# A feed-forward second product in seven block products, with its factors made at the gating, in a one-core decoder step

## The chip, the cores and the metric

The kernel runs on one core of a Trainium2 chip. The metric is device time in microseconds for one execution; the time before is the median of three runs, 1328.99 us (1328.46 to 1329.9). TensorE (PE) multiplies, VectorE (DVE) and ScalarE (ACT) work on tiles, GpSimd (POOL) hardly takes part in the stage told of here, SyncE (SP) issues all transfers. PEld stands for TensorE's weight loads.

## What is computed

One layer of a decoder for 1024 prompt tokens and 64 sample tokens, width 1024: normalisation, a combined projection, two kinds of gated linear recurrence over heads, an output projection with residual, and then the feed-forward part, which this change is about:

```
x = x + (silu(h @ w1) * (h @ w3)) @ w2        h = RMSNorm(x)
y = RMSNorm(x)
```

w1 and w3 are 1024 x 2816, w2 is 2816 x 1024, all in 32-bit floats. The result of `silu(..) * (..)` is called the hidden values.

## The kernel before

**Split numbers.** Every 32-bit matrix is split in two fp32r parts, hi and lo: ScalarE copies to hi, VectorE subtracts to get lo. A product is three matmuls (hi hi, hi lo, lo hi; the helper `three`, L2353 to L2355), or two where the stationary operand holds hi and lo side by side (`both`, L2360 and L2361, for the 64 sample rows).

**The groups (first and third matrix).** The 2816 hidden columns are worked off in 11 groups of 256 (GROUPS). The tokens are two pairs: pair 0 is the first 512 prompt tokens (blocks of 256), pair 1 the second 512 and the sample tokens (blocks of 288). For a group, w1 (w = 0) and w3 (w = 1) are each multiplied by seven block products (the Winograd form of Strassen's scheme) in place of eight: P1, P5, P6, P2, P7, P3, P4, each 4 x 3 matmuls for a pair, summed in four PSUM banks for each pair. Between products ScalarE copies a bank to another as its start value (`act_step`: `seed_e`, L1414; `seed_g`, L1433) and takes the silu of the four blocks C11, C22, C12, C21 (L1404); VectorE adds banks (L2193, L2198) and multiplies by the gate (L2188, L2203, and `dve_gate`, L2212). VectorE also makes the block sums of the next weight unit (`block_sums`, L1710 to L1715) and its lo parts (`block_lo`, L1724 and L1728), ScalarE its hi parts (`block_hi`, L1091 and L1093), a unit ahead of their use. A matmul waits for the lo parts by the count `wl_dve`.

**The order of the groups.** `N_SEQ` is 17 steps: pair 0 runs alone in steps 0 to 5 (LEAD = 6), both pairs in steps 6 to 10, pair 1 alone in steps 11 to 16. In the first six steps pair 1's normalisation, transposes and factors are made besides (`act_lead`, `dve_lead`, with `f_sums`, `f_lo_parts` L1694, `f_lo_sums` L1700). Pair 1 opens its banks (L2881) when the last factor is there. Steps 7 to 9 are a hardware loop. All engines work strictly in the order written here; every step is a list of the seven products, and each engine's part of a product is called in that order.

**SP's queue.** In each step SP issues the loads of the next step's two weight units (1 MB each, L671) and, when the group's four gate products are counted (`gat_dve`, four for a group), the store of the hidden block to memory (`store_gated`, L685): 512 KB for pair 0, 576 KB for pair 1. ScalarE's silu of C11 of the next group waits for that store (`g_st`).

**The second product.** Rounds r = 0 to 3: two halves of the prompt by two halves of w2's 1024 columns; in rounds 2 and 3 the sample rows too. A round has 11 units of w2 (256 x 512, loaded by `load_w2` L727, split by `w2_hi` L1527 and `w2_lo` L2267), and in rounds 0 and 2 the half's hidden values are loaded (`load_hidden` L718), split and kept in SBUF for two rounds. For each of 22 hidden tiles and each of four token tiles a `three` of 512 columns is summed in that tile's bank; `add_y` (L2290) adds the bank to the residual in `x2`, then come squares (L1566), the root, the last normalisation (L2304) and the store of a tile.

## Time and profile before

| | |
|---|---|
| median of three runs | 1328.99 us (1328.46 to 1329.9) |
| the profiled execution | 1329.68 us, span 1327.9 us |
| TensorE, matmuls | 1301.8 us busy (98%), 9464 |
| VectorE, ScalarE | 746.1 us (56%), 603.1 us (45%) |
| DMA | 153.18 MB, 115 GB/s over the span |
| granted TensorE clock | 0.997 in the mean |

The time of an execution is the span from the first to the last instruction and what lies around it. The profile gives each engine's busy time; a matmul's recorded duration overlaps its neighbours', so the rate of matmuls is read from the distance of their starts. A wait is put down to what ended it. Times in the trace are microseconds from the span's start: pair 0's first product begins at 588, pair 1's at 715, the second product at 1061, the end is at 1327.9.

### The profile page before, as it was taken

The numbers are of one execution on the slowest core, as the hardware profiler recorded it, in microseconds if no ns is written. First come the engines' busy times: TensorE is split into PE (matmuls) and PEld (weight loads), VectorE is DVE, ScalarE is ACT, GpSimd is POOL, SyncE is SP. The second block draws the span as 40 slices with busy tenths as digits, with TensorE's granted clock in tenths as the row PEclk, the third lists the DMA queues.
The fourth block names the chain that finished last, engine by engine and source line by source line (L and its number), as shares of the span: only waits on it lengthen the run. The fifth ranks groups of instructions, "written<-read, shape, count | busy, mean of one in ns | idle before, by whom it ended". The sixth has DMA issues, their size and how long they took to land.

```text
span 1327.9 us, 23054 instructions
## 1 busy us (share of the span) xinstructions
PE 1301.8 (98%) x9464; PEld 1185.0 (89%) x9464; DVE 746.1 (56%) x1081; ACT 603.1 (45%) x978; POOL 62.0 (5%) x105
## 2 busy tenths in 40 slices
PE   7999999999999999999999999999999999999998
PEld 6997899898887888999999999999999988888886
DVE  5333675756225776688897544455787753462223
ACT  5224545633226556558665344433555542452112
POOL 0000321000000320000000000000000000000000
PEclk9999999999999999999999999999999999999999
DMA  5622210534212114225233212121333485655221
GB/s 193 159 71 92 91 38 33 176 107 148 95 68 95 64 65 171 71 103 212 103 114 109 82 49 97 65 97 51 129 114 131 146 288 185 202 181 206 64 79 72
DMA packets 49228, 153.18 MB, mean 115 GB/s; under 512 B 3792, under 2 KB 17392, under 8 KB 40176
## 3 DMA queue, kind: packets, MB, share of 16 engines
q1 hardware_dynamic: 49136, 151.88, 33.2%
q8 instruction: 67, 1.10, 0.3%
q14 instruction: 25, 0.20, 0.1%
HBM read 126.90 MB, written 24.71 MB: 114 GB/s over the span
## 4 chain that ended last, share of the span: by engine, by line
PE 85%; DVE 7%; ACT 3%; DMA 2%; issue 2%; SPq 0%; DVEq 0%; ACTq 0%
PE ps L2353 25%; PE ps L2355 25%; PE ps L2354 25%; PE ps L2360 1%; PE ps L2361 1%; PE ps L2707 1%; PE ps L2703 1%; PE ps L2590 1%; PE ps L2690 1%; PE ps L2680 1%; DMA x_res<-gated_hidden 1%; ACT wb_b L1091 1%; DMA raw<-in_wstream_a 1%; PE ps L2668 1%; DVE wb_b L1724 0%
## 5 line engine op out<-in xcount | busy, mean ns | idle before, releaser
L2353 PE MATMUL ps<-f_hi,wb_a 128*128 128x256 f32 (+1 forms) x528 | 152.8, 289 | 3.2 <-ACT ps L1414 3.2
L2353 PE MATMUL ps<-h_hi,whi 128*128 128x320 f32 (+2 forms) x464 | 155.2, 334 | 0.5 <-DVE h_lo L1662 0.5
L2353 PE MATMUL ps<-f_hi,wb_b 128*128 128x256 f32 (+1 forms) x528 | 152.7, 289 | 2.2 <-ACT ps L1433 2.2
L2355 PE MATMUL ps<-f_hi,wb_b 128*128 128x256 f32 (+1 forms) x528 | 152.8, 289 | 0.0
L2355 PE MATMUL ps<-h_hi,wlo 128*128 128x320 f32 (+2 forms) x464 | 152.7, 329 | 0.0
L2355 PE MATMUL ps<-f_hi,wb_a 128*128 128x256 f32 (+1 forms) x528 | 152.7, 289 | 0.0
L2354 PE MATMUL ps<-h_lo,whi 128*128 128x320 f32 (+2 forms) x464 | 152.7, 329 | 0.0
L2354 PE MATMUL ps<-f_lo,wb_a 128*128 128x256 f32 (+1 forms) x528 | 152.5, 289 | 0.0
L2354 PE MATMUL ps<-f_lo,wb_b 128*128 128x256 f32 (+1 forms) x528 | 152.5, 289 | 0.0
L2353 PEld LDWEIGHTS ps<-f_hi,wb_a 128*128 128x128 f32 x528 | 100.1, 190 | 3.8 <-DVE wb_b L1728 2.6
L2353 PEld LDWEIGHTS ps<-f_hi,wb_b 128*128 128x128 f32 x528 | 100.1, 190 | 2.7 <-DVE wb_a L1728 1.5
L2355 PEld LDWEIGHTS ps<-f_hi,wb_b 128*128 128x128 f32 x528 | 100.1, 190 | 0.0
L2355 PEld LDWEIGHTS ps<-f_hi,wb_a 128*128 128x128 f32 x528 | 100.1, 190 | 0.0
L2354 PEld LDWEIGHTS ps<-f_lo,wb_a 128*128 128x128 f32 x528 | 100.1, 190 | 0.0
L2354 PEld LDWEIGHTS ps<-f_lo,wb_b 128*128 128x128 f32 x528 | 100.1, 190 | 0.0
L2353 PEld LDWEIGHTS ps<-h_hi,whi 128*128 128x128 f32 x464 | 87.3, 188 | 7.8 <-DVE h_lo L1662 0.7
L2355 PEld LDWEIGHTS ps<-h_hi,wlo 128*128 128x128 f32 x464 | 87.2, 188 | 7.1
L2354 PEld LDWEIGHTS ps<-h_lo,whi 128*128 128x128 f32 x464 | 87.3, 188 | 6.4
L1724 DVE TENSOR_TENSOR wb_a<-x_res,wb_a 128x1024 fp32r<-128x1024 f32 x34 | 41.6, 1224 | 67.0 <-ACT wb_a L1091 66.9
L1628 DVE TENSOR_TENSOR wlo<-raw,whi 128x2048 fp32r<-128x2048 f32 (+1 forms) x27 | 58.6, 2171 | 32.7 <-ACT whi L959 32.6
L2353 PE MATMUL ps<-whi,pr_main 128*128 128x256 f32 x256 | 75.2, 294 | 1.3 <-DVE pr_main L1743 1.0
L2354 PE MATMUL ps<-wlo,pr_main 128*128 128x256 f32 x256 | 73.2, 286 | 0.0
(428 smaller groups left out, 3092.8 us busy)
## 6 DMA issues: line engine op xcount, KB each, us to landing
raw<-in_wstream_g SPq DMA_DIRECT2D x44, 512.0 KB, 4.5
raw<-in_wstream_a SPq DMA_DIRECT2D x19, 1024.0 KB, 4.9
raw<-in_wstream_f SPq DMA_DIRECT2D x17, 1024.0 KB, 5.9
x_res<-in_wstream_f SPq DMA_DIRECT2D x17, 1024.0 KB, 4.8
raw<-in_wstream_b SPq DMA_DIRECT2D x16, 1024.0 KB, 4.8
gated_hidden<-x_res SPq DMA_DIRECT2D x11, 576.0 KB, 3.4
x_res<-gated_hidden SPq DMA_DIRECT2D x11, 576.0 KB, 4.3
x_res<-in_x_prompt SPq DMA_DIRECT2D x12, 512.0 KB, 6.8
```

Of the source, the lines that this page charges most:

```text
L1091: nc.scalar.activation(blocks_of(SPLIT_AT[b])[0], sums_of(SPLIT_AT[b]), ACT.Copy).then_inc(wh_act, 2)
L1628: nc.vector.tensor_tensor(wlo[s][:, first:size], raw_of(u)[:, first:size], whi[s][:, first:size].bitcast(F32), ALU.subtract).then_inc(lo_d ...
L1724: nc.vector.tensor_tensor(lo, sums_of(SPLIT_AT[b]), hi.bitcast(F32), ALU.subtract).then_inc(wl_dve, 2)
L2353: nc.tensor.matmul(out, a_hi, b_hi, start=first, stop=False, skip_group_check=goes_on)
L2354: nc.tensor.matmul(out, a_hi, b_lo, start=False, stop=False, skip_group_check=goes_on)
L2355: return nc.tensor.matmul(out, a_lo, b_hi, start=False, stop=last, skip_group_check=goes_on)
L2360: nc.tensor.matmul(out, a, b_hi, start=first, stop=False)
L2361: return nc.tensor.matmul(out, a, b_lo, start=False, stop=last)
L2590: nc.tensor.matmul(ps[:, g, :].rearrange("p (n t) -> p n t", n=4), ones, sum_place(C, g), start=True, stop=True).then_inc(ss_pe, 1)
L2668: nc.tensor.matmul(ps[a:a + 32, g, o + a:o + a + 32], p_main[r, c, KTL + slot, a:a + 32], p_main[r, c, QT + slot, a:a + 32], start=True, s ...
L2680: last = nc.tensor.matmul(ps[0:64, g, o + 64:o + SC], k_64[h][r, slot, :], q_64[h][r, slot, :], start=True, stop=True)
L2690: last = nc.tensor.matmul(ps[lo:lo + kw, bank, at * V:(at + 1) * V], kT_st[:, slot, lo:lo + kw], val[:, c, n * V:(n + 1) * V], start=True, ...
```

## The change

The second product is made by seven block products as well: for each half of 512 tokens the hidden values are a 2 x 2 block matrix (256 tokens by every second tile of 128 hidden columns), w2 too (1408 rows by 512 columns). The sums of the scheme are made in two places. VectorE makes those of the hidden blocks right behind the gating, in the groups (`gated_sums`: three sums behind product P3, one behind P4), so that seven factors of 256 columns are stored for a group (0.92 MB for each pair; for pair 1 the sample columns go apart, in rows of 128 bytes). The sums of w2's blocks are made during steps 6 to 11 in 22 pieces: SP loads a piece (four blocks of 128 x 256), VectorE makes four sums in place, SP stores them. `gat_dve` counts eight in place of four for a group.

The second product is then a stream of 90 chunks, six for each of 15 entries: seven products for the first half, eight for the second, the eighth (P8) for the sample rows alone, which go through the plain 2 x 2 form (P1, P2, P3, P8). A chunk is two groups (the last of six: one) of a w2 factor and a hidden factor, 128 x 1536 in all. Four raw buffers, six split slots; SP loads chunk v when chunk v-4 is split, ScalarE and VectorE split four chunks ahead in their order. The residual of both halves stays in SBUF. The start semaphores of three memsets on POOL become one.

```diff
+SEQ2 = [(0, b) for b in range(N_PROD)] + [(1, b) for b in (P1, P5, P6, P2, P7, P3, P8, P4)]
+CHUNKS = (GROUPS + 1) // 2
+AHEAD = 4
+RAWS = 4
...
             def store_gated(s, p):
...
-                sp.wait_ge(gat_dve[p], s * 4 + (4 - 4 * LEAD * p))
...
+                sp.wait_ge(gat_dve[p], s * 8 + (8 - 8 * LEAD * p))
...
+                if p == 0:
+                    sp.dma_start(place(0, N_PROD), factors0[:]).then_inc(g_st[p], 16)
+                else:
+                    sp.dma_start(place(0, 3), gsum[p]).then_inc(g_st[p], 16)
+                    sp.dma_start(place(3, N_PROD), sil[p][:, :, 0:256]).then_inc(g_st[p], 16)
...
             def sp_group(s, pairs, ahead):
+                pieces = pieces_of(s)
+                if isinstance(s, int) and s == LEAD:
+                    sp.wait_ge(fl_dve, 8 + 2 * QK)
+                for k in range(min(pieces, 2)):
+                    load_piece(s, k)
                 for w in range(2 * ahead):
                     sp.wait_ge(wl_dve, s * 14 + 7 * (w + 1))
                     load_f(w, unit_src(s + 1, w))
...
+                    for k in range(2 * w, min(pieces, 2 * w + 2)):
+                        store_piece(s, k)
+                    for k in range(2 * w + 2, min(pieces, 2 * w + 4)):
+                        load_piece(s, k)
                 for p in pairs:
                     store_gated(s, p)
...
+            for v in range(AHEAD):
+                load_chunk(v)
             store_gated(N_SEQ - 1, 1)
...
+            for v in range(AHEAD, N_CHUNK):
+                load_chunk(v)
+                if v == 5:
+                    sp.wait_ge(prod_pe[1], 14 * GROUPS)
+                    sp.dma_start(x2[:, 0], xd[0:4].rearrange("t p d -> p t d")).then_inc(x2_ld[0], 16)
...
+                if v == 21:
+                    sp.wait_ge(x2_ld[0], 16)
+                    sp.dma_start(x2[:, 1], xd[4:8].rearrange("t p d -> p t d")).then_inc(x2_ld[0], 16)
...
+            def gated_sums(s, b, p):
+                g = s - LEAD * p
+                c11, c12, c21, c22 = (sil[p][:, e, 0:256] for e in range(4))
+                s1, s2, s4 = (gsum[p][:, e, :] for e in range(3))
+                if b == P3:
+                    some(g_st[p], g * (48 if p else 16))
+                    dve.wait_ge(gat_dve[p], g * 8 + 3)
+                    nc.vector.tensor_tensor(s1, c12, c22, ALU.add).then_inc(gat_dve[p], 1)
+                    dve.wait_ge(gat_dve[p], g * 8 + 4)
+                    nc.vector.tensor_tensor(s2, s1, c11, ALU.subtract).then_inc(gat_dve[p], 1)
+                    nc.vector.tensor_tensor(c12, c11, c12, ALU.subtract).then_inc(gat_dve[p], 1)
+                else:
+                    dve.wait_ge(gat_dve[p], g * 8 + 7)
+                    nc.vector.tensor_tensor(s4, c21, s2, ALU.subtract).then_inc(gat_dve[p], 1)
...
                         if w == 1 and b in (P7, P3):
                             for p in pairs:
                                 dve_gate(s, b, p)
+                        if w == 1 and b in (P3, P4):
+                            for p in pairs:
+                                gated_sums(s, b, p)
+                        if b in (P5, P2) and 2 * w + (b == P2) < pieces_of(s):
+                            piece_sums(s, 2 * w + (b == P2))
...
+            def y_chunk(q, c, i):
+                h, b = SEQ2[q]
+                n = min(2, GROUPS - 2 * c)
+                hi, lo = chunk_slot(c)
+                bank = PRODUCTS[b][1]
+                for e in range(n):
+                    a = slice(512 * n + 256 * e + P * i, 512 * n + 256 * e + P * (i + 1))
+                    w = slice(512 * e, 512 * (e + 1))
+                    done = three(ps[0:P, 4 * i + bank, :], hi[:, a], lo[:, a], hi[:, w], lo[:, w],
+                                 PRODUCTS[b][2] and (c, e) == (0, 0), 2 * c + e == GROUPS - 1, True)
```

## Rows read from the trace of the kernel before

**Rows 1.** The page: busy time, share of the span and instructions of each engine.

```profile
PE 1301.8 (98%) x9464; PEld 1185.0 (89%) x9464; DVE 746.1 (56%) x1081; ACT 603.1 (45%) x978; POOL 62.0 (5%) x105
```

**Rows 2.** Windows: stretch, length, busy time (records) by engine, PEclk, DMA share, GB/s.

```profile
650.00:700.00 50.00, 47.41 (x396) 47.06 (x395) 46.01 (x73) 33.72 (x67) 0.00 (x0) 1.00 0.36 128
...
681.00:684.00 3.00, 0.61 (x7) 0.43 (x5) 2.45 (x3) 3.00 (x10) 0.00 (x0) 1.00 0.00 0
...
950.00:1000.00 50.00, 50.00 (x378) 50.00 (x377) 38.86 (x60) 26.72 (x50) 0.00 (x0) 1.00 0.38 132
1075.00:1100.00 25.00, 25.00 (x112) 20.68 (x112) 12.93 (x11) 10.26 (x10) 0.00 (x0) 1.00 0.92 311
...
1324.00:1327.90 3.90, 0.00 (x0) 0.00 (x0) 1.38 (x2) 0.00 (x0) 0.00 (x0) 0.50 0.70 269
```

**Rows 3.** TensorE's waits from 587 to 716 us: total, times, longest.

```profile
PE ps L2353 <- ACT ps L1414: 3.2, 3, 2.4
```

**Rows 4.** The chain that ended last, in order of time: start, us, engine, tile, line.

```profile
587.84 0.39 PE ps L2881
...
603.56 0.42 DVE sil L2203
...
713.89 1.28 DVE f_lo L1700
```

**Rows 5.** Timeline of TensorE in the second product: start, us; 76 starts apart.

```profile
1299.68 0.39 PE L2353 MATMUL ps<-whi,g_b 128*128 128x512 f32 x1
...
1316.90 0.39 PE L2355 MATMUL ps<-w_rest,g_b 128*128 128x512 f32 x1
```

**Rows 6.** Timeline of VectorE around C12's gating in groups 0 to 4.

```profile
602.42 1.23 DVE L1724 TENSOR_TENSOR wb_b<-x_res,wb_b 128x1024 fp32r<-128x1024 f32 x1 [0.33 <-ACT wb_b L1091]
...
624.09 1.22 DVE L1724 TENSOR_TENSOR wb_b<-x_res,wb_b 128x1024 fp32r<-128x1024 f32 x1 [1.32 <-ACT wb_b L1091]
...
646.15 1.23 DVE L1724 TENSOR_TENSOR wb_b<-x_res,wb_b 128x1024 fp32r<-128x1024 f32 x1 [0.33 <-ACT wb_b L1091]
...
668.33 0.42 DVE L2198 TENSOR_TENSOR post<-ps,post 128x256 f32<-128x256 f32 x1
668.78 0.42 DVE L2212 TENSOR_TENSOR sil<-sil,post 128x256 f32<-128x256 f32 x1
669.12 1.22 DVE L1724 TENSOR_TENSOR wb_b<-x_res,wb_b 128x1024 fp32r<-128x1024 f32 x1
...
692.70 1.22 DVE L1724 TENSOR_TENSOR wb_b<-x_res,wb_b 128x1024 fp32r<-128x1024 f32 x1
```

**Rows 7.** DMA rates in 40 slices of 42-62 us, 287.4-293 us, 1074-1094 us.

```profile
GB/s 147 229 426 393 410 365 280 220 220 236 213 230 221 221 225 216 210 292 287 293 291 290 289 289 292 292 287 292 291 341 381 426 393 410 426 49 16 16 0 0
...
GB/s 0 0 0 0 0 0 18 245 300 293 289 293 289 282 274 227 230 322 325 282 289 278 293 289 293 293 285 300 278 216 179 176 183 282 311 340 468 359 234 351
...
GB/s 295 410 270 78 111 352 373 369 332 332 332 344 250 303 348 393 311 160 225 315 234 258 291 360 274 311 336 283 270 295 295 287 328 319 401 434 418 401 426 434
```

**Rows 8.** DMA issues of the page: size of one, median us from issue to landing.

```profile
gated_hidden<-sil SPq DMA_DIRECT2D x11, 512.0 KB, 3.0
```

**Rows 9.** Timeline of VectorE: pair 1's last gate product of groups 10 and 16.

```profile
927.24 0.45 DVE L2203 TENSOR_TENSOR x_res<-x_res,ps 128x288 f32<-128x288 f32 x1 [0.26 <-PE ps L2355]
...
1064.62 0.45 DVE L2203 TENSOR_TENSOR x_res<-x_res,ps 128x288 f32<-128x288 f32 x1
```

**Rows 10.** Timeline of ScalarE with pair 1 alone.

```profile
992.73 1.06 ACT L1091 ACTIVATE wb_b<-x_res 128x1024 fp32r<-128x1024 f32 x1 [1.25 <-PE ps L2355]
...
1000.66 0.41 ACT L1404 ACTIVATE x_res<-ps 128x288 f32<-128x288 f32 x1 [0.24 <-PE ps L2355]
...
1002.26 0.40 ACT L1433 ACTIVATE ps<-ps 128x288 f32<-128x288 f32 x1 [0.67 <-PE ps L2355]
```

**Rows 11.** Line L2353 from 1040 us: durations, first and last start, forms.

```profile
L2353 PE MATMUL ps<-whi,g_a x40: 387/389/395, 1061.1 to 1269.8; 128*128 128x512 f32 x40
```

**Rows 12.** Timeline of VectorE at the end.

```profile
1323.96 1.41 DVE L2304 SCALAR_TENSOR_TENSOR x<-x,small,x_res 128x512 f32<-128x512 f32 x2 [0.60 <-ACT small L966]
```

More of the change, by code:

```diff
@@ new lines, in chunk_lo, with sample_lo, add_y @@
+                hi, lo = (x[:, 0:size] for x in chunk_slot(c))
+                nc.vector.tensor_tensor(lo, raws[v % RAWS][:, 0:size], hi.bitcast(F32), ALU.subtract).then_inc(wl_dve, 1)
+            def sample_lo():
+                dve.wait_ge(fh_act, 17)
+                nc.vector.tensor_tensor(g_samp[:, :, NS:2 * NS], raw_samp[:], g_samp[:, :, 0:NS].bitcast(F32),
+                                        ALU.subtract).then_inc(fl_dve, 1)
+            def add_y(q, i):
+                h, b = SEQ2[q]
+                upper, half_cols, bank = Y_ADDS[b]
+                dve.wait_ge(y_pe, y_end(q, i))
+                if b == P5 and i == 0:
+                    dve.wait_ge(x2_ld[0], 16 * (h + 1))
+                if b == P7:
+                    dve.wait_ge(seed_g[i], 2 * GROUPS + h + 1)
+                    dve.wait_ge(y_dve, y_count(h, P5, i))
+                if b == P3:
+                    dve.wait_ge(y_dve, y_count(h, P6, i))
+                x = x2[:, h, i + 2 * upper, C_COLS * half_cols:C_COLS * (half_cols + 1)]
+                nc.vector.tensor_tensor(x, ps[:, 4 * i + bank, :], x, ALU.add).then_inc(y_dve, 1)
@@ new lines, in add_sample @@
+            def add_sample(q):
+                e = SEQ2[q][1] == P8
+                x = x_res[0:NS, 8, C_COLS * e:C_COLS * (e + 1)]
+                dve.wait_ge(y_pe, y_ends(q))
+                dve.wait_ge(x2_ld[1], 32)
+                nc.vector.tensor_tensor(x, ps[0:NS, BANK_A if e else BANK_G, :], x, ALU.add).then_inc(ys_dve, 1)
+                dve.wait_ge(fold_act, 2 + e)
+                dve.wait_ge(ys_dve, 2 * e + 1)
+                nc.vector.tensor_tensor(x, x, y_fold, ALU.add).then_inc(ys_dve, 1)
@@ L2890, in pe_step @@
                     else:
-                        some(gat_dve[p], g * 4 - 3)
+                        some(gat_dve[p], g * 8 - 7)
                 elif b == P5:
@@ L2944, in _, with open_whole @@
                 pe_group(s, pairs_of(s))
-            def y_part(r, t, kt):
-                v = W2_ROUND * r + kt // 2
-                o = ps[0:P, Y_BANKS[r][t], :]
-                g = hidden_tiles(kt // 2)[:, kt % 2]
-                w_hi, w_lo = (x.rearrange("p (k n) -> p k n", k=2)[:, kt % 2] for x in w2_slots[v % W2_SLOTS])
-                first, last = kt == 0, kt == HID_T - 1
-                if t < 4:
-                    done = three(o, g[:, t * P:(t + 1) * P], g[:, HALF + t * P:HALF + (t + 1) * P], w_hi, w_lo, first, last)
-                else:
-                    done = both(o, g[:, 1024:1152], w_hi, w_lo, first, last)
-                if last:
+            def open_whole(i, bank):
+                nc.tensor.matmul(ps[:, 4 * i + bank, :], chunk_slot(3)[0][:, 0:P], chunk_slot(3)[0][:, 0:512], start=True, stop=True)
@@ L3018, in _layout @@
     wstream_f = np.stack([quarters(w, 256 * i) for i in range(GROUPS) for w in (w1, w3)])
-    wstream_g = np.stack([np.stack([unit(w2[256 * j:256 * (j + 1)], 256, 512 * q, 512) for j in range(W2_ROUND)])
-                          for q in range(2)])
+    wstream_g = w2.reshape(GROUPS, 2, P, 2, C_COLS).transpose(1, 3, 2, 0, 4).reshape(4, P, GROUPS, C_COLS)
     consts = np.zeros((P, C_STORED), np.float32)
```

510 lines of the change are left out of this document (267 added, 243 removed).

## The prediction

> **What bounds the kernel now.** The page's busy table first: TensorE is busy for 98% of the span [rows 1], so in most stages only fewer matmuls, or a new wait, can move the end. The windows then show which stages have room. With two pairs, and with pair 1 alone (950 to 1000 us), TensorE has no idle time and VectorE works 78%; but from 588 to 715 us, where pair 0 runs alone and VectorE also prepares pair 1's factors, VectorE is busy 46 of 50 us and TensorE loses 2.6 of them [rows 2], most on ScalarE's copies [rows 3]. The chain of waits says who is behind that: it leaves TensorE at the first bank opening, at 587.84, and from 603 to 714 us runs nearly all through VectorE's sums, splits and factors [rows 4]. That stretch, which the change loads further, has little slack. In the second product itself TensorE is full.
>
> **What the change removes.** Before, the second product takes 4 rounds x 22 hidden tiles x 4 token tiles x 3 = 1056 matmuls of 512 columns, and 88 for the sample rows. After, each half takes 7 products x 11 groups x 2 token tiles x 3 = 462, so 924 in all; the 88 stay, and four open the banks: 1016. From the first to the second row of [rows 5] lie 76 starts in 17.22 us, 0.2266 us each, so 128 fewer are worth **29.0 us**. They lie on the path.
>
> **Sums at the gating.** Four VectorE operations of 128x256 per pair and group: three behind the C12 product, one behind C21. A dependent one starts 0.45 us after the one it needs, an independent one 0.34 us [rows 6]. The three move the split behind them by 0.45 + 0.45 + 0.34 = 1.24 us, the fourth moves the next by 0.45: 1.69 us a group. In the stretch of pair 0 alone five such places lie ahead of the last factor at 713.89 us [rows 4]. In groups 0 and 2 VectorE idled 0.33 us just there, in group 1 1.32 us, in 3 and 4 not at all [rows 6]: 1.36 + 0.45 + 1.36 + 1.69 + 1.69 = **6.5 us** later. Upper end 5 x 1.69 = 8.4; lower end 0, if ScalarE's and TensorE's other waits swallow it. I take 6.5, as the chain is tight. In the later groups the same work lies beside 22 us of matmuls or more (168 x 0.132 with pair 1 alone, [rows 2]) and VectorE's idle time there; if that cover is short, pair 1 pays up to 1 us a group.
>
> **Pieces of w2.** 22 pieces, four dependent sums each (some 1.8 us by the same spacings), with a load and a store of 0.52 MB on SP's queue, from group 6 on. VectorE waits for a piece in order, and behind it stand the next unit's splits and C22, for which ScalarE waits ahead of pair 1's seed copy. A group's stores grow from 0.52 and 0.59 MB to 0.92 and 0.98 MB in 1 KB rows, and are queued ahead of the next group's first piece. Nothing shows such rows: 512-byte stores run at about 290 GB/s, 512-byte loads at 220 to 290 [rows 7], the 512 KB store of 2 KB rows needs 3.0 us [rows 8]; I take 350 for the stores, between the first and the last of these, and 290 for the piece. Let T be the end of a group's matmuls (927.2 for group 10, where VectorE's last multiply is released [rows 9]). VectorE's own work ends near T+3.4, the stores leave SP from T+3, occupy the engines from T+4 to T+10, and the piece lands near T+12.4; VectorE wanted it at T+7. With two pairs C22 then comes at T+18.1 and the seed is due at T+19.7: free, by 1 us. In **group 11**, with pair 1 alone, the same delay meets products of 12 x 0.132 = 1.6 us (378 records in 50 us [rows 2]): piece sums, two splits and the second piece put C22 at T+18.1, C12 and ScalarE's copies behind it put the seed that the third product needs at T+21.1, where it was due at T+14.4. I take **6 us**, ends 0 and 8. In groups 12 to 16 only the stores grow. Silu of C11, at 1000.66, must wait for the previous store; the seed copy behind it stood at 1002.26 and TensorE needs it 1.5 us later [rows 10]. The three stores land about 3 us later than the one did, the silu starts some 1.7 us late, and the seed is in time by half a microsecond. For this, the two-pair groups and VectorE's later gating together I take 1.5 us, ends 0 and 8. None of these can gain: they only add work and transfers.
>
> **The chunk stream.** A chunk is 0.79 MB for 12 matmuls, 2.72 us of TensorE: 289 GB/s must arrive. Splits fit beside it: 1.5 times a 1024-column copy of 1.06 us on ScalarE [rows 10] and a subtract of 1.22 us on VectorE [rows 6] is 1.6 and 1.8 us. The first half's loads are 7 x 11 x 0.393 = 30.3 MB, twice 2.1 MB of residual, 1.5 MB of samples, norm vector and sample residual, and 0.98 MB of the last store: 36.9 MB while TensorE has 7 x 66 x 0.2266 = 104.7 us of work. Between 1075 and 1100 the engines were busy 0.92 at 311 GB/s [rows 2], so 338 when full: 109.2 us, 4.5 more than TensorE. To this comes the start: VectorE's last multiply [rows 9] came 3.6 us after the second product began at 1061 [rows 11], with it the last stores, and only behind them chunk 4 is loaded, which lands near 12 us and is split near 15.4, where TensorE wants it at 10.9: 4.6 us. Chunk 6 follows behind the 2.1 MB of residual and waits again. Sum **9.1 us**, I take 9. Ends: 0 to 3 if the engines hold what the residual's load reaches, 401 to 434 GB/s [rows 7], and 18.5 if a mixed stream gets no more than 311. I take 338 because these rows are the nearest mixture.
>
> The Trainium skill's page "DMA: Bandwidth & Descriptors" (Specifications) gives a limit of about 358 GB/s from HBM for a core. By it the first half's loads would take 103 us and the wait would be about 3 us, the sum 1316. The residual's load in this trace went above that figure, the mixed one stayed below it, so the rows decide.
>
> **The end.** The last tile but one is added earlier relative to the last matmul, and the normalisation that kept VectorE until the last tile's at 1323.96 [rows 12] can move up: -0.5 us, ends -1 and +0.5. Merged start semaphores cost nothing: they count the same memsets in the same order.
>
> **Sum.** -29.0 + 6.5 + 6 + 1.5 + 9 - 0.5 = -6.5 us. The profiled execution took 1329.68 us (span 1327.9 and 1.8 around it), 0.69 above the median of the runs; so 1329.68 - 6.5 - 0.69 = **1322.5 us**, own range 1314 to 1330.
>
> **Rivals.** *Covered:* the gating's sums vanish in waits that ScalarE causes anyway, and the loads keep ahead. -29 + 2 + 4 + 3 - 0.5 = -20.5, 1308.5 us. For it: VectorE has idle places in groups 0 to 2; against it: the chain. *Loads become the bound, slower:* place, the first half of the second product; price, 36.9 MB over the rate, less 104.7, plus 4.6; at 311 GB/s 18.5 us, the total +3 (1332), at 290 27 us and 1340. It decides from about 312 GB/s downwards, so near the rate of 1075 to 1100; for it, that each chunk is two loads with 2 KB rows among them and only four buffers; against it, that the 0.92 there was not full. Price as a case: 1335. *Stores hold the groups, slower:* if stores in 1 KB and 128-byte rows land 2 us later than I take, the seeds are late in some ten groups by 1.5 us: +15, 1337. *The clock falls:* the granted clock stays at 1.00 (2.4 GHz) through TensorE's 2.4 us wait between 681 and 684, but is 0.50 (1.2 GHz) at the end, after the last matmul [rows 2]. If the two waits of over 4 us at the start of the second product send it there, a chunk at half clock costs 2.72 us more, twice: 1328. The Trainium skill's page "TensorE: Matmul & The Clock Gate" (HAM oscillation) says that a matmul kernel with waits between its bursts restarts cold each time; no wait in the middle of this trace shows it. That the change does less than it says is part of the count: the sample rows gain nothing.
>
> **How the numbers follow.** A measurement of this kernel tells about 0.2% (2.7 us) from no change. Forecast 0.40 (of it 0.33 faster, 0.05 same, 0.02 slower), covered 0.16, loads 0.24 (0.04 of it same), stores 0.10, clock 0.10 (0.05 faster, 0.04 same, 0.01 slower). Faster 0.33 + 0.16 + 0.05 = 0.54; same 0.13; slower 0.33. The range reaches from just past the covered case, 1307, to the loads case at 290 GB/s, 1340; below and above lie about 2 in 10.
>
> **What would show it.** Right: 512-column starts still 0.227 us apart; the first matmul of pair 1 6 us later after 587; a gap of TensorE near 7 us in group 11; two gaps of 4 to 5 us in the first two products, none in the second half. Wrong: a wait before most chunks of the first half, whose seven products then take over 118 us; gaps of TensorE in every group of pair 1; or pair 1's first matmul no later than before, which would mean that the chain had slack after all.

## The result and the profile after

The changed kernel takes **1334.67 us** (median of 11 runs, 1331.94 to 1338.56) where the kernel before takes 1329.21 beside it: a ratio of **1.0045, 95% interval 1.0032 to 1.0058**. It is slower by 0.45%, where the forecast said 1322.5 us and faster; the time lies inside the whole range of 1307 to 1340 us, and outside the forecast's own of 1314 to 1330. The profiled execution took 1336.73 us, 7.05 more than that of before, and all times of the trace below are from it.

Of the page after, three lines answer to [rows 1], to the clock's line and to the chain's shares:

```profile
PE 1286.3 (96%) x9336; PEld 1170.1 (88%) x9336; DVE 874.7 (66%) x1279; ACT 655.8 (49%) x1000; POOL 62.1 (5%) x105
...
PEclk9999999999999999999999999999899999999999
...
PE 75%; DVE 9%; DMA 8%; ACT 4%; issue 3%; SPq 1%; DVEq 0%; ACTq 0%
```

The matmuls went down from 9464 to 9336, the 128 of the forecast, but TensorE is now idle for 4% of the span instead of 2%, and the chain that ended last lies for 8% of the span on transfers, where it was 2%. In one slice the granted clock is under 0.9, which no slice of before was.

The windows after, the first three of the same stretches as in [rows 2], columns as there:

```profile
650.00:700.00 50.00, 45.01 (x348) 44.45 (x348) 44.59 (x75) 32.55 (x64) 0.00 (x0) 0.93 0.36 122
950.00:1000.00 50.00, 46.61 (x331) 46.36 (x330) 41.76 (x70) 24.04 (x44) 0.00 (x0) 0.93 0.47 158
1075.00:1100.00 25.00, 20.73 (x98) 17.47 (x98) 11.81 (x15) 7.03 (x7) 0.00 (x0) 0.89 0.64 230
1100.00:1150.00 50.00, 46.88 (x202) 38.10 (x201) 33.40 (x24) 29.59 (x23) 0.00 (x0) 0.99 0.98 357
```

Read the first column of busy time (TensorE) together with the third number from the end (granted clock): in each of these stretches TensorE has gaps, and the clock is under 1.00, which it never was there before. The last row shows what the DMA engines give when they are full: 357 GB/s, not the 338 that the forecast took.

Where the gaps are, the timeline of TensorE says (the matmuls that waited 1 us or more from 650 us on; in brackets the wait and what ended it):

```profile
660.15 0.36 PE L2443 MATMUL ps<-f_hi,wb_b 128*128 128x256 f32 x1 [1.89 <-ACT ps L1494]
...
691.39 0.36 PE L2443 MATMUL ps<-f_hi,wb_a 128*128 128x256 f32 x1 [2.15 <-ACT ps L1475]
...
711.83 0.36 PE L2443 MATMUL ps<-f_hi,wb_b 128*128 128x256 f32 x1 [2.03 <-ACT ps L1494]
...
948.86 0.37 PE L2443 MATMUL ps<-f_hi,wb_b 128*128 128x288 f32 x1 [2.17 <-ACT ps L1494]
...
955.68 0.58 PE L2443 MATMUL ps<-f_hi,wb_a 128*128 128x288 f32 x1 [3.39 <-DVE x_res L2254]
...
1096.02 0.79 PE L2443 MATMUL ps<-slots_b 128*128 128x512 f32 x1 [4.27 <-DVE slots_b L2362]
...
1104.16 0.50 PE L2443 MATMUL ps<-slots_a 128*128 128x512 f32 x1 [1.22 <-DVE slots_a L2362]
...
1147.16 0.50 PE L2443 MATMUL ps<-slots_b 128*128 128x512 f32 x1 [1.89 <-DVE slots_b L2362]
...
1199.47 0.47 PE L2450 MATMUL ps<-slots_a,g_samp 128*128 128x512 f32 x1 [3.03 <-DVE x L2383]
```

Three places: the stretch of pair 0 alone (called the lead from here), group 11, and the first half of the second product with the change of halves at its end. No wait of 0.5 us stands in the groups with two pairs or in groups 12 to 16. Three lengths follow from the first matmuls of each stage, and they are the measure of everything below. The **lead**, from the second bank opening (587.84 before, 588.27 after; the forecast calls it the first, but pair 0's first product begins 6 us ahead of it) to pair 1's first matmul (715.21, 724.91); the **groups**, from there to the second product's first matmul (1061.1, 1079.76); the **second product**, from there to its last (1320.98, 1328.03).

| kernel | lead | groups | second product | median us | ratio to before (95%) |
|---|---|---|---|---|---|
| before | 127.4 | 345.9 | 259.9 | 1329.21 | 1 |
| changed | 136.6 | 354.9 | 248.3 | 1334.67 | 1.0045 (1.0032 to 1.0058) |
| filler in the lead | 135.2 | 354.6 | 248.5 | 1334.82 | 1.0037 (1.0023 to 1.0051) |
| filler in group 11 | 135.2 | 353.5 | 249.9 | 1335.84 | 1.0046 (1.0029 to 1.0063) |
| narrow sums | 132.2 | 354.0 | 245.9 | 1329.16 | 0.9999 (0.9988 to 1.0009) |
| sums on GpSimd | 146.3 | 377.7 | 245.9 | 1369.97 | 1.0297 (1.0270 to 1.0323) |
| silu later | 134.4 | 355.0 | 248.1 | 1334.64 | 1.0034 (1.0022 to 1.0046) |
| silu later, narrow sums | 131.1 | 355.2 | 245.1 | 1330.40 | 1.0011 (0.9996 to 1.0026) |
| pieces first | 136.6 | 349.6 | 245.3 | 1328.53 | 0.9995 (0.9983 to 1.0007) |
| chunks 4 to 7 early | 135.2 | 353.8 | 241.4 | 1331.07 | 1.0011 (1.0000 to 1.0023) |
| stream, late bursts | 136.5 | 353.8 | 242.1 | 1329.34 | 0.9990 (0.9978 to 1.0001) |
| stream, in pieces | 135.2 | 353.6 | 234.1 | 1322.61 | 0.9951 (0.9937 to 0.9965) |
| all, GpSimd sums | 143.3 | 356.9 | 244.0 | 1343.85 | 1.0109 (1.0084 to 1.0134) |
| all, VectorE sums | 133.9 | 347.2 | 233.1 | **1311.62** | **0.9867 (0.9846 to 0.9889)** |

The lengths are of one profiled execution each. Where an edit does not touch a length (the lead in six of the rows, for instance) it scatters by 0.7 us either way, and the clock goes with it: 135.2 us in the three executions with one fall of the clock there, 136.5 to 136.6 in the three with 6.8 us or more at half clock. The second product, untouched, lies between 245.1 and 249.9; its wait at the change of halves alone varies there from 0.2 to 3.7 us.

### The profile page after: what moved, and what is told of

Same layout as the page of the kernel before. It is cut to its first block, busy times and chain, and to the rows that moved or that the text cites. A ratio compares the mean times of both kernels' runs of the same rounds, so it can differ in the third digit from the quotient of the medians.

```text
span 1334.9 us, 23349 instructions
## 1 busy us (share of the span) xinstructions
PE 1286.3 (96%) x9336; PEld 1170.1 (88%) x9336; DVE 874.7 (66%) x1279; ACT 655.8 (49%) x1000; POOL 62.1 (5%) x105
## 4 chain that ended last, share of the span: by engine, by line
PE 75%; DVE 9%; DMA 8%; ACT 4%; issue 3%; SPq 1%; DVEq 0%; ACTq 0%
PE ps L2443 22%; PE ps L2445 22%; PE ps L2444 21%; DMA x_res<-gated_factors 5%; DVE slots_a L2362 1%; DMA gated_factors<-factors 1%; ACT slots_a L1579 1%; PE ps L2797 1%; PE ps L2793 1%; PE ps L2680 1%; PE ps L2780 1%; PE ps L2450 1%; PE ps L2451 1%; DVE slots_b L2362 1%; PE ps L2770 1%
## 5 line engine op out<-in xcount | busy, mean ns | idle before, releaser
L2443 PE MATMUL ps<-f_hi,wb_a 128*128 128x256 f32 (+1 forms) x528 | 154.7, 293 | 5.9 <-DVE x_res L2254 3.4
L2445 PE MATMUL ps<-f_hi,wb_a 128*128 128x256 f32 (+1 forms) x528 | 154.5, 293 | 0.0
L2443 PEld LDWEIGHTS ps<-f_hi,wb_a 128*128 128x128 f32 x528 | 102.0, 193 | 6.5 <-DVE wb_a L1784 3.6
L2445 PEld LDWEIGHTS ps<-f_hi,wb_a 128*128 128x128 f32 x528 | 102.0, 193 | 0.0
L2443 PE MATMUL ps<-slots_a 128*128 128x512 f32 x224 | 88.3, 394 | 1.8 <-DVE slots_a L2362 1.8
L2444 PE MATMUL ps<-slots_a 128*128 128x512 f32 x224 | 87.9, 392 | 0.0
L2445 PE MATMUL ps<-slots_a 128*128 128x512 f32 x224 | 87.7, 391 | 0.0
## 6 DMA issues: line engine op xcount, KB each, us to landing
x_res<-in_wstream_g SPq DMA_DIRECT2D x40, 512.0 KB, 4.8
w_sums<-x_res SPq DMA_DIRECT2D x22, 512.0 KB, 3.2
x_res<-w_sums SPq DMA_DIRECT2D x19, 512.0 KB, 3.9
```

The costliest lines, as they stand in the source:

```text
L2443: nc.tensor.matmul(out, a_hi, b_hi, start=first, stop=False, skip_group_check=goes_on)
L2444: nc.tensor.matmul(out, a_hi, b_lo, start=False, stop=False, skip_group_check=goes_on)
L2445: return nc.tensor.matmul(out, a_lo, b_hi, start=False, stop=last, skip_group_check=goes_on)
```

## The experiments

**1. Does the half clock cost the time?** Added up over the trace after, the clock below 1.00 takes 13.7 us from TensorE between the lead and the last matmul (1.2 of them while it stood waiting), as much as the forecast missed, and all of it stands in or right behind one of the waits shown (0.65 from 660 to 664 us, 0.50 from 956 to 960 and from 1096 to 1100). The first theory was therefore that each wait costs its length and the half clock behind it. Two kernels fill the waits with matmuls whose result nobody reads, so that TensorE does not stand still; the first in the lead:

```diff
+            def busy(bank, copied):
+                pe.wait_ge(ff_act, copied)
+                for _ in range(12):
+                    nc.tensor.matmul(ps[:, bank, 0:256], f_hi[0][:, 0, B11, 0:P], f_hi[0][:, 0, B11, :], start=True, stop=True)
...
                 elif b == P4:
+                    if isinstance(s, int) and s in (3, 5) and (w, p) == (0, 0):
+                        busy(6, 10 if s == 3 else 14)
                     pe.wait_ge(seed_g[p], m + 1)
```

(and one more of the kind ahead of the wait at 691.39)

> Three times 12 matmuls of 256 columns (1.44 us each at full clock) into a bank that is free are put ahead of the three waits of the lead behind which the clock fell (1.89 us at 660.15, 2.15 at 691.39, 2.03 at 711.83); all else as in the changed kernel. Theory (the wait is what makes the clock fall, and the fall costs about 1.7 us each time): the waits shrink to under 0.8 us, the granted clock stays at 1.00 between 640 and 716 us, pair 1's first matmul at about 720 us instead of 724.9, time about 1330 us. Rival (the clock falls for another cause than the waits, or the added matmuls only delay the work behind them): falls as before, first matmul at 724.9 or later, time 1335 or more.

The clock did stay up. The timeline of TensorE, the window of the lead and one of TensorE's waits in this kernel:

```profile
657.82 1.48 PE L2977 MATMUL ps<-f_hi 128*128 128x256 f32 x11
659.80 0.39 PE L2443 MATMUL ps<-f_hi,wb_b 128*128 128x256 f32 x1 [0.50 <-ACT ps L1494]
...
640.00:716.00 76.00, 71.62 (x590) 70.31 (x591) 68.78 (x116) 49.45 (x100) 0.00 (x0) 1.00 0.36 120
...
PE ps L2971 <- DVE f_lo L1756: 0.8, 1, 0.8
```

The filler ends in what was the wait, 0.50 us of it is left, and the granted clock is 1.00 throughout. But the lead is 135.2 us, as long as in other executions with one fall of the clock in it, and the median did not move. In the lead TensorE at half speed mostly arrives later at something that is late anyway: with the clock up, pair 1's first matmul waits 0.8 us for VectorE's last factor (the last line; in the kernel before it did too), and in the changed kernel it does not wait. So three falls, 5.1 us by the count, lengthened the lead by some 1.4 us (136.6 against 135.2), too little for the medians to show. The same was then tried in group 11, behind which nothing seemed short, with 14 matmuls ahead of each of its two waits:

> In group 11 (the first of pair 1 alone) of the changed kernel 14 matmuls of 256 columns (1.7 us at full clock) into a bank of pair 0 that is free are put ahead of each of the two waits (2.17 us at 948.86, 3.39 at 955.68); nothing else is changed. Unlike in the lead, nothing is short behind them: TensorE waits for nothing from there to the second product. Theory (there the fall of the clock is a cost of its own, beside the wait that it follows): the clock stays over 0.95 between 944 and 968 us, the groups from pair 1's first matmul to the second product take 351 to 352 us instead of 354.9, time about 1331.5 us, ratio to the kernel before about 1.002. Rival (what the clock gives back is lost at the next wait, as in the lead, where three falls less gave 1.5 us): groups at 354 us or more, time 1334 or more.

Again the clock held and the time did not follow: 353.5 us for the groups, between what theory and rival asked for, and 1335.84 for the whole. Part of the gain went into a wait of 0.78 us at 956.71, for ScalarE's copy, that the changed kernel does not have. A second comparison needs no edit. In an execution of a later kernel (the stream in pieces), whose group 11 is that of the changed kernel, the same two waits of 2.17 and 3.29 us were followed by no fall. The window from 944 to 968 us, first of the changed kernel:

```profile
944.00:968.00 24.00, 18.44 (x118) 18.03 (x117) 15.19 (x27) 8.51 (x16) 0.00 (x0) 0.86 0.61 208
```

and of the stream in pieces:

```profile
944.00:968.00 24.00, 17.83 (x131) 17.22 (x130) 16.43 (x32) 9.59 (x18) 0.00 (x0) 1.00 0.63 218
```

The granted clock is 0.86 in the one and 1.00 in the other; the groups take 354.9 and 353.6 us. So the 3.4 us that the clock seems to take here (0.14 of 24) are worth 1.3 at most; behind the two waits of the second execution stands one of 0.70 us more that the changed kernel does not have. The theory fell in these two places: of the 5.1 and 3.4 us that the clock took there, 1.4 and 1.3 at most reached the length of the stage. For the second product no run parts the two.

**2. The lead: VectorE's sums, or the store?** Narrow sums take the work out and leave every wait and signal:

```diff
-                c11, c12, c21, c22 = (sil[p][:, e, 0:256] for e in range(4))
-                s1, s2, s4 = (gsum[p][:, e, :] for e in range(3))
+                n = 2 if isinstance(s, int) and 0 < s < LEAD else 256
+                c11, c12, c21, c22 = (sil[p][:, e, 0:n] for e in range(4))
+                s1, s2, s4 = (gsum[p][:, e, 0:n] for e in range(3))
```

> In groups 1 to 5 (pair 0 alone) the four sums of gated blocks keep their place, their waits and their signals but work on 2 of 256 columns, so most of those sums are left out; the rest is the changed kernel. The run with filler matmuls left pair 1's first matmul at 723.0 us at full clock, so the theory now says: the lead is late because VectorE has 1.7 us more to do in each group of it, and the clock costs 2 us there at most. Theory: pair 1's first matmul at 717 to 719 us (724.9 in the changed kernel, 715.2 in the one before), time about 1328 us (1326 to 1330). Rival (the longer store of the pair's seven blocks, for which ScalarE's silu of C11 waits 1.04 us at 657.8, makes the lead late): 722 us or later, time 1332 or more.

The lead fell from 136.6 to 132.2 us: 4.4 of the 9.2 that it had gained, less than the theory wanted and more than the rival allowed. It has one fall of the clock; against the executions with one fall (135.2) it is 3.0. TensorE still waited 0.95 to 1.9 us at P4 in four of the five groups from the second on. VectorE's spacings were as in [rows 6], here in the changed kernel around C12's sums of group 0:

```profile
602.56 0.43 DVE L2280 TENSOR_TENSOR factors<-factors 128x256 f32<-128x256 f32 x1
603.02 0.43 DVE L2282 TENSOR_TENSOR factors<-factors 128x256 f32<-128x256 f32 x1
603.36 0.42 DVE L2283 TENSOR_TENSOR factors<-factors 128x256 f32<-128x256 f32 x1
603.70 1.22 DVE L1780 TENSOR_TENSOR wb_b<-x_res,wb_b 128x1024 fp32r<-128x1024 f32 x1
```

The split stands 1.14 us behind the first sum. So the arithmetic is not the rest. What else holds P4 shows in the timeline of ScalarE in the changed kernel:

```profile
657.78 0.39 ACT L1465 ACTIVATE factors<-ps 128x256 f32<-128x256 f32 x1 [1.04 <-DMA gated_factors<-factors]
658.06 0.62 ACT L1154 ACTIVATE wb_a<-x_res 128x512 fp32r<-128x512 f32 x1
658.58 1.15 ACT L1128 ACTIVATE f_hi<-con 128x1152 fp32r<-128x1152 f32 x1
659.63 0.37 ACT L1494 ACTIVATE ps<-ps 128x256 f32<-128x256 f32 x1
```

Silu of C11 (L1465) writes where the previous group's factors still go out, so it waits for the store, and the copy for which TensorE waits at 660.15 (L1494) is queued behind it on ScalarE. No such wait on a store stands in the lead of before. The chain that ended last says the same. In the changed kernel it goes through three such stores between 603 and 725 us, as it does with narrow sums, and before through none:

```profile
605.74 4.82 DMA gated_factors<-factors
628.08 4.84 DMA gated_factors<-factors
652.38 5.31 DMA gated_factors<-factors
```

The store grew, as the page's DMA issues show; before it was 512.0 KB and 3.0 us [rows 8]:

```profile
gated_factors<-factors SPq DMA_DIRECT2D x11, 896.0 KB, 4.8
```

Before this was clear, the sums went to GpSimd, which idles here:

```diff
-                    nc.vector.tensor_tensor(s1, c12, c22, ALU.add).then_inc(gat_dve[p], 1)
+                    nc.gpsimd.tensor_tensor(s1, c12, c22, ALU.add).then_inc(sum_pool[p], 1)
```

(and the other three alike, with a count of their own for the stores)

> All four sums of gated blocks of both pairs are made by GpSimd, which does nothing else in this part, instead of VectorE; nothing is left out. Theory (VectorE's time in the lead is what is short): pair 1's first matmul at 717 to 719 us as in the run with narrow sums, two-pair groups as before, time about 1328 us. Rival 1 (GpSimd's sums are slow, so the stores of factors and ScalarE's next silu wait for them): first matmul at 722 or later. Rival 2 (GpSimd's work slows VectorE's beside it): VectorE's split of 128x1024 takes over 1.35 us instead of 1.23 where they overlap, first matmul at 721 or later.

The lead became 146.3 us long, the groups 377.7 and the time 3% longer; both rivals came true. From the groups of instructions of this kernel, GpSimd's first, one VectorE sum beside them, and ScalarE's wait in the lead:

```profile
L964 POOL TENSOR_TENSOR factors<-factors 128x256 f32<-128x256 f32 x11 | 15.0, 1362 | 0.9
...
L1799 DVE TENSOR_TENSOR x_res<-x_res 128x512 f32<-128x512 f32 x5 | 5.2, 1042 | 0.2
...
ACT factors L1498 <- DMA gated_factors<-factors: 7.8, 4, 2.6
```

A sum that VectorE makes in 0.42 us takes GpSimd up to 1.36; VectorE's sum of 128x512 took 1.04 us beside it instead of 0.69; and the stores, which wait for the sums, hold ScalarE for 7.8 us instead of 2.1. The store, made later, went with longer waits at P4 in every group of the lead from the second on (2.6 to 4.9 us); as VectorE was slower too, the run alone does not part the two.

Then silu of C11 got a place behind the copy that TensorE wants:

```diff
-                elif w == 0 and b == P2:
-                    act.wait_ge(prod_pe[p], done)
-                    some(g_st[p], g * (48 if p else 16))
-                    silu(p, C11, bank_of(p, BANK_A))
...
                     if w == 0:
+                        some(g_st[p], g * (48 if p else 16))
+                        silu(p, C11, bank_of(p, BANK_A))
                         act.wait_ge(c22_dve[p], m + 1)
                         silu(p, C22, post[p][:, 0, :])
```

> ScalarE's silu of C11, which waits for the store of the pair's previous blocks, is issued behind the copy of P7's bank instead of ahead of it (two places later in ScalarE's order); nothing else is changed and nothing is left out. Theory, as the runs with narrow sums and with GpSimd's sums left it (narrow sums gave back 4.4 us of the lead, later sums made every silu and the copy behind it later): the other half of the lead's loss, and the 2.2 us at 948.86, is ScalarE held at that silu by the store, with P7's copy queued behind it, for which P4 waits. The waits of P4 on that copy then go from 10.6 us in all (six, without the one of 691.39) to under 4; pair 1's first matmul at 719 to 721 us instead of 724.9, the wait at 948.86 under 0.5 us, time 1327 to 1330 us. Rival (VectorE alone is the bound of the lead; the silu's wait covers what VectorE would make it wait for anyway): first matmul at 723 us or later, time 1332 or more.

The lead gave 2.2 us back (134.4; two falls of the clock here, three there), the chain there goes through no store any more, and the wait at 948.86 went; but the time did not move. In group 11 the next wait had taken both, as TensorE's waits there say (total, times, longest):

```profile
PE ps L2441 <- DVE x_res L2252: 5.9, 1, 5.9
```

5.9 us where 2.17 and 3.39 had been: C12 was late on its own account. Both edits of the lead together:

> The silu's new place and the narrow sums of groups 1 to 5 together (most of those sums are left out). Theory (the lead's loss is these two, and they add): pair 1's first matmul at 715 to 717 us, as in the kernel before (715.2), time about 1323 to 1326 us. Rival (they are two names for one wait, or a third cause is there): first matmul at 719 us or later.

131.1 us, so 5.5 of the 9.2 us, less than was expected. The clock blurs the parts. Taken from executions with one fall in the lead each (135.2 without an edit), narrow sums give 3.0 us, the silu's place 1.3 (133.9, the last row of the table) and both together 4.1: they add, one execution each. The medians, 1329.16 with narrow sums and 1330.40 with both, show nothing of the silu's place. With group 0's sums still whole, some 3.7 us of the lead are unaccounted for and stay open.

**3. Group 11: the pieces' place on SyncE's queue.**

```diff
+                if pieces and pieces_of(s + 1):
+                    for k in range(2):
+                        load_piece(s + 1, k)
                 for p in pairs:
                     store_gated(s, p)
```

(and the next group no longer loads its first two pieces itself)

> SyncE issues the first two piece loads of the next group before the stores of gated factors instead of behind them. Theory (group 11's gaps come from the pieces' place behind the stores on SyncE's queue): the waits of 2.17 us at 948.86 and 3.39 us at 955.68 and the half clock of 952 to 964 us are gone, the second product starts about 9 us earlier (1071 instead of 1079.8 us), time about 1326 us. Rival 1 (VectorE's piece sums themselves make group 11 late, wherever the loads stand): start at 1077 or later, time 1332 or more. Rival 2 (the piece loads wait for the last piece stores to land and now hold the stores of factors behind them): ScalarE's silu of C11 waits longer in each of groups 7 to 10, start later than 1079.8, time over 1337.

The 3.39 us went, the 2.17 us became 1.79, since that one is the silu behind the store, as ScalarE's timeline in the changed kernel has it:

```profile
947.49 0.41 ACT L1465 ACTIVATE x_res<-ps 128x288 f32<-128x288 f32 x1 [3.59 <-DMA gated_sample<-x_res]
...
948.31 0.40 ACT L1494 ACTIVATE ps<-ps 128x288 f32<-128x288 f32 x1
```

The groups fell to 349.6 us, the second product began 5.4 us earlier, and the median 1328.53 is 6.1 under the changed kernel's: the theory's direction, two thirds of its size. 2.9 us of the profiled execution's gain lie in the second product, which the edit does not touch. Neither rival showed.

**4. The second product: rate, bursts or places?** First the four chunks behind the last stores:

```diff
             for v in range(AHEAD):
                 load_chunk(v)
-            store_gated(N_SEQ - 1, 1)
             for e in range(2):
                 sp.wait_ge(pc_st[e], 8 * N_PIECE)
+            for v in range(AHEAD, 2 * AHEAD):
+                load_chunk(v)
+            store_gated(N_SEQ - 1, 1)
```

(and the first half's residual behind chunk 8 instead of chunk 5)

> The loads of chunks 4 to 7 of the second product are issued before pair 1's last stores instead of behind them, and the first half's residual (2.1 MB) after chunk 8 instead of after chunk 5. Theory (chunk 4 is late because its load stands behind a store that waits for the last gating; the stream as a whole keeps up): the wait of 4.27 us at 1096.0, the one of 1.22 at 1104.2 and the half clock of 1092 to 1104 us are gone, the second product takes about 240 us instead of 248.6, time about 1326 us. Rival (the DMA rate bounds the stream, so a wait only moves): the product stays within 2 us of 248.6, with a wait of 3 us or more at a chunk between 8 and 24, time 1332 or more.

The 4.27 us at chunk 4 are gone, waits of 0.6 and 1.1 us stand a little later, and the product takes 241.4 us, as the theory said. But a wait of 3.15 us at 1140.3, chunk 22, is one that the rival asked for, and the median gave back 3.6 us, not 8: it follows the 2.1 MB of the second half's residual, loaded after chunk 21. Moving that and the sample's rows to later chunks, and the sample's product behind the prompt's chunk at the change of halves:

> The second product's stream in another order: chunks 4 to 7 loaded before pair 1's last stores, the first half's residual after chunk 8, the sample's gated rows after chunk 28, the norm's weights after 32 and the second half's residual after chunk 38 instead of 21; the sample's product at the change of halves is issued after the prompt's chunk instead of before it. Theory (the stream's rate is enough, only bursts and places make TensorE wait): of the 8.8 us of waits left in the second product with chunks 4 to 7 early (0.6, 1.1, 0.6, 3.15, 1.9, 0.6, 0.8), the 3.15 us near 1140 and the 1.9 us at the change of halves go too; the second product takes 235 to 237 us (248.3 in the changed kernel, 241.4 with the early chunks), no half clock in it, time 1323 to 1326 us. Rival (the DMA rate bounds the first half, so waits only move): the product stays at 240 us or more, with waits of 3 us or more in sum between 1100 and 1250 us.

This missed: 242.1 us, with 2.63 us at 1107.8, where the first residual now came, and 3.12 at the change of halves, ahead of which the second now came. The waits had followed the bursts, from chunks 6 and 22 in the changed kernel to chunk 9 and the change of halves; that the last of them is the burst's is not shown, as this wait is as long in executions without a burst there (3.03 in the changed kernel). In pieces of 0.5 MB, each placed ahead of the sum that reads it:

```diff
+        RESIDUAL_AT = [8, 12, 18, 24, 43, 49, 55, 61]
...
-                if v == 38:
-                    sp.wait_ge(x2_ld[0], 16)
-                    sp.dma_start(x2[:, 1], xd[4:8].rearrange("t p d -> p t d")).then_inc(x2_ld[0], 16)
+                if v in RESIDUAL_AT:
+                    n = RESIDUAL_AT.index(v)
+                    h, t, col = n // 4, (2, 0, 0, 2)[n % 4], (512, 512, 0, 0)[n % 4]
+                    if n:
+                        sp.wait_ge(x2_ld[0], 16 * n)
+                    sp.dma_start(x2[:, h, t:t + 2, col:col + 512],
+                                 xd[4 * h + t:4 * h + t + 2, :, col:col + 512].rearrange("t p d -> p t d")).then_inc(x2_ld[0], 16)
```

> The stream's new order as in the run before, but each half's residual in four pieces of 0.5 MB (the first half's after chunks 8, 12, 18 and 24, the second's after 43, 49, 55 and 61), each ahead of the sum that reads it. Theory (the two waits left in the run before, 2.63 us at 1107.8 and 3.12 at the change of halves, came from the bursts of 2.1 MB ahead of them): both under 1 us, no half clock in the second product, which takes 234 to 237 us (242.1 with the bursts), time 1324 to 1327 us. Rival (the mean rate of the first half, 340 GB/s with all that it loads, is the bound): the waits come back at other chunks, the product at 240 us or more.

234.1 us and a median of 1322.61, as the theory said but for 1.28 us left at the change of halves. The window from the second product's first matmul to the change of halves, in the changed kernel:

```profile
1079.76:1199.47 119.71, 109.30 (x469) 88.91 (x467) 80.70 (x64) 64.09 (x51) 0.00 (x0) 0.97 0.91 323
```

and in this one:

```profile
1079.23:1184.90 105.67, 105.67 (x468) 87.49 (x467) 76.27 (x61) 60.39 (x48) 0.00 (x0) 1.00 0.94 329
```

At nearly the same rate and share of the DMA engines, TensorE stood still for 10.4 us in the one and nowhere in the other. It is not the order alone, though: rate times length gives 38.7 MB in the first and 34.8 in the second, as three of the four pieces of the second half's residual (1.6 MB of the difference) now come behind the change of halves. Whether all of it, in small pieces, would have fitted into the first half, no run shows; the two orders that left it there in bursts waited 7.4 and 5.8 us from chunk 8 to the change of halves.

**5. All of it.** With GpSimd's sums:

> All of it together and nothing left out: sums on GpSimd, piece loads ahead of the stores, the stream's new order, and in the last two-pair group pair 1's stores ahead of pair 0's. Theory (three places, each with waits and the half clock behind them, lost 36 us against the count of matmuls): lead 717 us, groups 346 to 349 us instead of 354.9, second product about 236 us instead of 248.3, so the last matmul at about 1301 us and the time at 1304 to 1310 us, 1.5 to 2 per cent under the kernel before. Rival (the gains overlap: what one place gives back is lost at the next one, VectorE or the DMA rate being the bound of the whole): 1315 us or more.

1343.85 us, lost to these sums in the lead (143.3 us) and in groups 11 to 16 (groups 356.9 us, with waits for ScalarE's copy in each), and in the second product to the burst behind chunk 8 (4.25 us at chunk 9). With VectorE's sums, the silu's new place, the pieces first, the stream in pieces, and in the last two-pair group pair 1's stores ahead of pair 0's:

> The silu's new place, the piece loads ahead of the stores, the stream's order with the residual in pieces, and in the last two-pair group pair 1's stores ahead of pair 0's; sums on VectorE, nothing left out. Theory (the three places add): pair 1's first matmul at 720 us, groups about 348 us (354.9 in the changed kernel), second product about 236 us (248.3), last matmul about 1304 us, time 1309 to 1314 us, 1.1 to 1.5 per cent under the kernel before. Rival (what one place gives is lost at the next): 1320 us or more.

**1311.62 us, 0.9867 of the kernel before (0.9846 to 0.9889)** and 23.05 us under the changed kernel, with nothing left out. Its page and TensorE's waits from pair 1's first matmul on:

```profile
PE 1275.1 (98%) x9336; PEld 1160.8 (89%) x9336; DVE 874.4 (67%) x1279; ACT 655.8 (50%) x1000; POOL 62.1 (5%) x105
...
PE ps L2451 <- DVE slots_b L2370: 0.9, 1, 0.9
PE ps L2451 <- ACT ps L1485: 0.7, 1, 0.7
PE ps L2451 <- DVE slots_a L2370: 0.6, 1, 0.6
PE ps L2458 <- DVE x L2391: 0.3, 1, 0.3
```

The same 9336 matmuls and the same 1279 operations of VectorE as in the changed kernel, but TensorE is back at 98% and waits 2.5 us in 590 where the changed kernel waited 17. Outside the lead it was not the added work that cost most of the time, but where it stood in the queues: the groups are now 1.3 us over those of before, the second product 2.2 us over the count of its matmuls (230.9).

## Why the prediction was wrong

By its own sum, against the lengths of the table of kernels: it had -6.5 us, the profiled execution shows +7.05.

- **Matmuls, -29.0.** Right. 128 fewer, starts still 0.2266 us apart [rows 5]; with the waits taken out the second product takes 233.1 us with 1.8 of waits in it, against 259.9 - 29.0 = 230.9.
- **Sums at the gating, +6.5; measured +9.2 in the lead.** The spacings in the changed kernel are those forecast, but the narrow sums gave 4.4 us back for five groups of six, 3.0 of it at the same number of falls: the sums were priced too high. What the step missed is the store. It counted the grown stores for pair 1's groups only; in the lead silu of C11 waits for pair 0's, and the copy for P4 behind it. Moving the silu gave 1.3 to 2.2 us, the clock some 1.4; the rest is open. Two readings behind the step were too strong: the chain of before runs through VectorE for about half of the stretch from 603 to 714 us, not nearly all of it, and VectorE's 78% is that of pair 1 alone (with two pairs it is busy 105 of 212 us).
- **Pieces in group 11, +6, and other groups, +1.5; measured +9.0.** Of it 5.6 us are two waits and 2.9 the half clock behind the second. The place and the mechanism were right, and pieces ahead of the stores gave 5.2 us back. Groups 12 to 16 and the two-pair groups lost nothing, so the 1.5 belongs to group 11, where the silu behind the store added 2.17 us: the mechanism that the forecast had worked out for groups 12 to 16 struck one group earlier, behind the stores of two pairs.
- **Chunk stream, +9; measured +17.4** (248.3 - 230.9). **This is the step that failed.** It divided the loads by a mean rate, 338 GB/s, which gave 4.5 us, added 4.6 for chunk 4, and put half clock, the change of halves and the second half at nothing. Chunk 4 waited 4.27 us, as forecast, and chunk 6 behind the residual, as the text said. In place of the 4.5 us of rate stood three waits of 6.1 us in sum: 1.22 and 1.89 directly behind the two loads of 2.1 MB, and 3.03 at the change of halves, where the sample's bank waited for a sum on VectorE that stood behind splits behind loads. To them come 1.4 us of waits near the end and 5.1 us of half clock. The text expected no gap in the second half; the first matmul of that half had one. The chunks' early loads gave 6.9 us of the 17.4 back, the residual in pieces, three of them later, 14.2 in all. The forecast's 338 GB/s itself is not refuted: 34.8 MB take 103.0 us at it, as an estimate, less than TensorE's 104.7, and the run in which TensorE stood still nowhere in the first half loaded no more.
- **The end, -0.5.** The time from last matmul to last instruction is 6.9 us in both: nothing.
- **The rivals.** "Loads become the bound" came nearest in time (1335), but its rates of 290 to 311 GB/s are not those measured (323 over the first half, 357 with the engines full), and its signs stayed out: three chunks of the first half waited, not most, and the seven products took 116.7 us, not over 118. "Stores hold the groups" was wrong on groups 12 to 16, where no wait of 0.5 us stands; its mechanism showed in the lead and in group 11. "The clock falls" was right that it falls, and wrong on where: the sum priced it in no term, the rival at two chunks, and it fell in six places, two of them in the second product. Taken as a price it would explain too much, as the two fillers show. It seems to have been paid where nothing is late behind it: after the change of halves it stood at 0.57 for 4 us, 1.7 us lost, and the waits behind are those of the stream in pieces (0.6 and 0.8 us near the end of both), so none of them took it back. How much of the 3.4 us of half clock at chunk 4 was paid stays open; chunk 6 came late behind it in any case.

Beside these rows, the Trainium skill's page "TensorE: Matmul & The Clock Gate" (HAM oscillation), that a matmul kernel with waits between its bursts restarts cold, agrees with some waits here and not with others: the changed kernel has eleven of 1 us or more from 588 us on and six falls, and in the stream in pieces 2.17 and 3.29 us went by at 1.00. The limit of about 358 GB/s in the Trainium skill's page "DMA: Bandwidth & Descriptors" (Specifications), which the forecast set aside for 338, lies where the changed kernel's 357 of 1100 to 1150 us lies; with the filler in the lead, the 20 us from 1090 to 1110 ran at 398, so it is no ceiling here.

## What to carry to other kernels

When work is moved beside a full engine, list for every added store and load who waits for its landing and what is queued behind that waiting instruction; here three such queues (silu behind a store, pieces behind stores, chunks behind stores and bursts) cost more than the added arithmetic, and reordering them turned a loss of 0.45% into a gain of 1.3%. A stream's mean rate says whether it can keep up, not whether it does: look for bursts nearly as large as its buffers (2.1 MB here, beside four buffers of 0.79). And test what a lost clock costs before putting a price on it, with work that fills the wait: where the next thing was late anyway, here in the lead and in group 11, less than half of it reached the stage's length.

## What the runs showed of the hardware

- The granted clock fell in or behind some waits of 1.8 to 4.3 us and not at others of the same length: once at the 2.17 and 3.39 us in group 11 of the changed kernel, not at 2.17 and 3.29 us in that of the stream in pieces; not at 2.39 us in the lead of before. It also fell without a wait: in the kernel before it stood at 0.50 from 279.6 to 282.9 us, with TensorE busy for all of them and no wait of 0.2 us in the 20 us ahead. The changed kernel's runs, from 1331.94 to 1338.56 us, have mean clocks between 0.987 and 0.994.
- GpSimd's sums of 128x256 took 1.02 to 1.36 us where VectorE's take 0.42, and slowed a VectorE sum beside them from 0.69 to 1.04 us.
- A store of 896 KB in rows of 1 KB landed 4.8 us after its issue, one of 512 KB in rows of 2 KB took 3.0 (5.2 and 5.7 us per MB). A load of 128 KB took 2.0 us in the changed kernel, so this time is not in proportion to the size, and the two do not compare the rates of the rows.
